# Merge preparation inside the attention stage, marks in place of barriers, and the last 16 latent tokens in the MLP window before them

### What is the reference?

```
mod = silu(c) @ w_ada + b_ada          # shift1, scale1, gate1, shift2, scale2, gate2
h = rmsnorm(x) * (1 + scale1) + shift1
q, k, v, u, g = split(h @ w_in)
o = rmsnorm(diff_attention(q, k, v)) ; attn_out = o @ w_attn_proj
cv = silu(layernorm(dwconv31(glu(u)))) ; conv_out = cv @ w_conv_proj
merged = sigmoid(g[:1024]) * attn_out + sigmoid(g[1024:]) * conv_out
x = x + gate1 * (merged @ w_out)
h = rmsnorm(x) * (1 + scale2) + shift2
up = dwconv3(h @ w_up)                 # width 3 along the tokens, 2 x 2816 channels
x = x + gate2 * ((silu(up[:2816]) * up[2816:]) @ w_down)
y = rmsnorm(x) * w_final_norm
```

### What was edited?

Part 1, modulation: the product has the 2 condition columns as its stationary side and 512 columns of w_ada as the moving one; the two rows are copied and turned back into columns by 16 small transposes.

Part 2, attention to merge: the first group's loads are issued 70 steps before the end of attention, its squares, sums, statistics, variance and root run inside attention, and the gates of its first two steps follow the last attention step. TensorE, ScalarE and VectorE only leave a mark at the ends of attention and of merge and go on; SyncE and GpSimd still wait.

Part 3, merge: the root of the next group moves from step 3 to step 4 on ScalarE.

Part 4, merge to MLP: GpSimd issues the loads of the up weights as soon as the last output product has been read, ahead of its wait.

Part 5, MLP: the eighth window takes 526 tokens, 510 in the tiles as before and 16 (17 columns) in tiles and PSUM banks of their own.

```diff
 def p0_tensor(nc, k):
     for i in range(4):
         T.wait_ge(k.ld_wa[i], 16)
+        mm_group(T, rows[i][0:2, :], [(c.scT[:, kk, :], b.wa[i][:, kk, :]) for kk in range(8)]).then_inc(k.mod_mm, 1)
+    for i in range(4):
+        T.wait_ge(k.mod_row, i + 1)
         for jj in range(4):
-            last = mm_group(T, pmod[:, i * 4 + jj, :], [(b.wa[i][:, kk, jj * 128:(jj + 1) * 128], c.scT[:, kk, :]) for kk in range(8)])
+            j = 4 * i + jj
+            last = T.transpose(out=p.pb[:, 2 * j:2 * j + 2], in_=b.modrow[0:2, j * 128:(j + 1) * 128], identity=c.identf[0:2, 0:2])
...
+def phase_mark(eng, k):
+    eng.drain().then_inc(k.phase_done, 1)
...
 def p2_side():
+        if n == NSTEP - 10:
+            out.append(("ln", 0, 0, [n]))
+            out.append(("ln", 1, 0, [n]))
...
 def p2_gpsimd(nc, k):
+        if u == len(units) - 4:
+            G.wait_ge(k.macc_done, 128)
+            p3_channel_sums(nc, k, 0)
+            p3_square_sums(nc, k, 0)
...
 def p2_sync(nc, k):
+        if n == NSTEP - 70:
+            for i in range(2):
+                Y.wait_ge(k.st_cv[i], 16 * 2)
+                Y.wait_ge(k.st_on[i], 16 * 31)
+            mg = k.merge
+            Y.dma_start(out=mg.cvo[:], in_=k.cv_scr[:, :, 0:512].rearrange("c p t -> p c t")).then_inc(k.ld_cvo, 16)
...
 def p2_tensor(nc, k):
+        elif kind == "ln":
+            if g == 0:
+                T.wait_ge(k.cs_done, 3)
+                last = T.matmul(px[:], lhsT=c.onesf[:], rhs=k.p3.lnv[:], start=True, stop=True)
+            else:
+                T.wait_ge(k.ss_done, 3)
+                last = T.matmul(px[:], lhsT=c.onesf[:], rhs=k.p3.sq[:, 0, :], start=True, stop=True)
...
+        if kind == "ln":
+            T.wait_ge(k.side_mm, m + 1)
+            T.drain().then_inc(k.st_mm, 1)
...
+        if n == NSTEP + 1:
+            p3_gates(nc, k, 0)
+            p3_gates(nc, k, 1)
-    phase_end(T, k, 2)
+    phase_mark(T, k)
...
 def p2_scalar(nc, k):
-    phase_end(S, k, 2)
+        if n == NSTEP - 40:
+            p3_squares(nc, k, 0)
+    p3_root(nc, k, 0)
+    phase_mark(S, k)
...
 def p3_scalar(nc, k):
             if g + 1 < NG:
-                if d == 3:
-                    root(g + 1)
+                if d == 4:
+                    p3_root(nc, k, g + 1)
...
 def p4_windows():
-    for a in range(0, TS, 510):
-        W = min(510, TS - a)
-        r0, r1 = max(a - 1, 0), min(a + W + 1, TS)
+    for a in range(0, TS - 510, 510):
+        W = 510 if a + 1020 <= TS else TS - a
+        r0 = max(a - 1, 0)
+        r1 = min(max(a + W + 1, r0 + 512), TS)
...
+def p4_wup_loads(nc, k):
+    G.wait_ge(k.x1_gate, 8 * NG)
+    for i, (j0, j1) in enumerate(wup_chunks()):
+        G.dma_start(out=b.wup[:, j0 - NPRE:j1 - NPRE, :, :], in_=k.wup_scr[j0:j1].rearrange("j p k n -> p j k n")).then_inc(k.ld_wu[i], 16)
...
 def p3_gpsimd(nc, k):
+    p4_wup_loads(nc, k)
     phase_end(G, k, 3)
...
+def p4_extra(b, j, half):
+    return (b.pD[half][:, 0:17] if j % 2 == 0 else b.pT[half][:].rearrange("p k n -> p (k n)").bitcast(F32)[:, 0:17])
...
 def p4_tensor(nc, k):
+    T.wait_ge(k.x1_gate, 8 * NG)
...
-                mm_group(T, pp[:, 0:N], [(wup_tile(k, j, kk, half), b.h2T[:, kk, 0:N]) for kk in range(8)]).then_inc(k.up_mm, 1)
+                last = mm_group(T, pp[:, 0:N], [(wup_tile(k, j, kk, half), b.h2T[:, kk, 0:N]) for kk in range(8)])
+                if w[3] > 512:
+                    if j == 0:
+                        T.wait_ge(k.x2_gate, 2 * p4_out(wi)[0][0])
+                    last = mm_group(T, p4_extra(b, j, half), [(wup_tile(k, j, kk, half), b.h2X[:, kk, :]) for kk in range(8)])
+                last.then_inc(k.up_mm, 1)
```

More of the change, by code:

```diff
@@ L277, in p0_vector @@
     V.tensor_copy(out=c.colsA[:], in_=p.pa[:, 0:NROWS_A]).then_inc(k.cols_dve, 1)
-    V.wait_ge(k.mod_mm, 1)
+    rows = (p.pq, p.pk, p.pv, p.pmod)
+    for i in range(4):
+        V.wait_ge(k.mod_mm, i + 1)
+        V.tensor_copy(out=b.modrow[0:2, i * 512:(i + 1) * 512], in_=rows[i][0:2, :]).then_inc(k.mod_row, 1)
+    V.wait_ge(k.mod_mm, 5)
     V.wait_ge(k.cols_dve, 2)
-    pmod = p.pmod[:, 0:32].rearrange("p (j s) -> p j s", s=2)
+    pmod = p.pb[:, 0:32].rearrange("p (j s) -> p j s", s=2)
     for s in range(2):
@@ L706, in p2_side @@
             owed = 0.0
+        if n == NSTEP - 10:
+            assert cur is None and not work
+            out.append(("ln", 0, 0, [n]))
+            out.append(("ln", 1, 0, [n]))
     assert cur is None and not work and not pending
@@ L911, in p2_sync @@
                 load_prompt((q0 - TS) // TP + 1)
[L912 to L915, removed]
+    Y.drain().then_inc(k.phase_done, 1)
     for i in range(2):
@@ L1123, in take_side @@
         V.wait_ge(k.side_mm, m + 1)
-        if kind == "row":
+        if kind == "ln":
+            if g == 0:
+                p3_mean(nc, k, 0, px[:])
+            else:
+                p3_variance(nc, k, 0, px[:])
+            V.drain().then_inc(k.side_free[m % 2], 1)
+        elif kind == "row":
             V.tensor_tensor(out=row_dst(g, 1), in0=px[:], in1=b.brow[:], op=ALU.add).then_inc(k.side_free[m % 2], 1)
@@ L1207, in alloc_p3 @@
     b.wg, b.wap, b.wcp, b.cvo = m.wg, m.wap, m.wcp, m.cvo
+    b.sq = sb("sq", [128, 4, 512], F32)
+    b.cvT = [sb(f"cvT{i}", [128, 4, 512], BF16) for i in range(2)]
     b.hTw = [m.hTw[0], sb("hTw1", [128, 8, 512], BF16)]
     b.onTw = [m.onTw[0], sb("onTw1", [128, 4, 512], BF16)]
-    b.wout = sb("wout", [128, 8, D], BF16)
-    b.sg = [sb(f"sg{i}", [128, 2, 512], F32) for i in range(2)]
-    b.sq = sb("sq", [128, 4, 512], F32)
     b.lnv = sb("lnv", [128, 512], F32)
@@ L1218, in alloc_p3 @@
     b.tmp = [sb(f"tmp3_{i}", [128, 512], F32) for i in range(2)]
-    b.cvT = [sb(f"cvT{i}", [128, 4, 512], BF16) for i in range(2)]
+    b.sg = [sb(f"sg{i}", [128, 2, 512], F32) for i in range(2)]
+    b.wout = sb("wout", [128, 8, D], BF16)
     b.t1 = [sb(f"t1_{i}", [128, 512], F32) for i in range(2)]
@@ L1222, in alloc_p3 @@
     b.mergedT = [sb(f"mergedT{i}", [128, 8, 512], BF16) for i in range(2)]
+    b.live = sb.at
     b.xt = [sb(f"x3t{i}", [128, D], F32) for i in range(2)]
     b.x1t = [sb(f"x1t{i}", [128, D], F32) for i in range(2)]
-    b.pst = [ps(f"pst{i}", [128, 512], F32) for i in range(2)]
     b.pG = [ps(f"pG{i}", [128, 512], F32) for i in range(2)]
@@ L1229, in alloc_p3, with p3_gates @@
     b.pM = [ps(f"pM{i}", [128, 512], F32) for i in range(2)]
+    b.pst = [ps(f"pst{i}", [128, 512], F32) for i in range(2)]
     return b
+def p3_gates(nc, k, n):
+    T, b, g, d = nc.tensor, k.p3, n // 8, n % 8
+    if d == 0:
+        T.wait_ge(k.ld_h[g % 2], 16 * (g // 2 + 1))
+    for half in range(2):
+        if n == 0:
+            for i in range(4):
+                T.wait_ge(k.ld_w[i], 32)
+        if n >= 1:
+            T.wait_ge(k.sg_done, 2 * (n - 1) + half + 1)
+        c0 = half * D + d * 128
+        mm_group(T, b.pG[half][:], [(b.wg[:, kk, c0:c0 + 128], b.hTw[g % 2][:, kk, :]) for kk in range(8)]).then_inc(k.gate_mm, 1)
@@ new lines, in p3_channel_sums, with p3_square_sums @@
+def p3_channel_sums(nc, k, g):
+    G, b = nc.gpsimd, k.p3
+    G.wait_ge(k.ld_cvo, 16 * (g + 1))
+    if g >= 1:
+        G.wait_ge(k.st_mm, 2 * g)
+    G.tensor_tensor(out=b.lnv[:], in0=b.cvo[:, 0, :], in1=b.cvo[:, 1, :], op=ALU.add).then_inc(k.cs_done, 1)
+    for i in range(2):
+        G.wait_ge(k.cs_done, 3 * g + i + 1)
+        G.tensor_tensor(out=b.lnv[:], in0=b.lnv[:], in1=b.cvo[:, 2 + i, :], op=ALU.add).then_inc(k.cs_done, 1)
+def p3_square_sums(nc, k, g):
+    G, b = nc.gpsimd, k.p3
+    for i in range(3):
+        G.wait_ge(k.sq3_done, 4 * g + i + 2)
+        if i:
+            G.wait_ge(k.ss_done, 3 * g + i)
+        G.tensor_tensor(out=b.sq[:, 0, :], in0=b.sq[:, 0, :], in1=b.sq[:, 1 + i, :], op=ALU.add).then_inc(k.ss_done, 1)
@@ new lines, in p3_squares, with p3_root @@
+def p3_squares(nc, k, g):
+    S, b = nc.scalar, k.p3
+    S.wait_ge(k.ld_cvo, 16 * (g + 1))
+    if g >= 1:
+        S.wait_ge(k.st_mm, 2 * g)
+    for cc in range(4):
+        S.activation(out=b.sq[:, cc, :], in_=b.cvo[:, cc, :], func=AF.Square).then_inc(k.sq3_done, 1)
+def p3_root(nc, k, g):
+    S, b = nc.scalar, k.p3
+    S.wait_ge(k.var_done, 4 * g + 4)
+    if g >= 1:
+        S.wait_ge(k.nrm_done, 8 * g)
+    S.activation(out=b.rstd[:], in_=b.var[:], func=AF.Ln).then_inc(k.rstd3_done, 1)
+    S.wait_ge(k.rstd3_done, 2 * g + 1)
+    S.activation(out=b.rstd[:], in_=b.rstd[:], func=AF.Exp, scale=-0.5).then_inc(k.rstd3_done, 1)
@@ new lines, in p3_mean, with p3_variance @@
+def p3_mean(nc, k, g, pst):
+    V, b = nc.vector, k.p3
+    if g >= 1:
+        V.wait_ge(k.nrm_done, 8 * g)
+    V.tensor_scalar(out=b.mean[:], in0=pst, scalar1=1.0 / 512, scalar2=None, op0=ALU.mult).then_inc(k.var_done, 1)
+    V.wait_ge(k.var_done, 4 * g + 1)
+    V.tensor_tensor(out=b.msq[:], in0=b.mean[:], in1=b.mean[:], op=ALU.mult).then_inc(k.var_done, 1)
+def p3_variance(nc, k, g, pst):
+    V, b = nc.vector, k.p3
```

(113 more changed lines are left out.)

145 lines of the change are left out of this document (78 added, 67 removed).

### What did one profiled run look like?

One profiled execution on the slowest core, in us unless ns is written; L12 is line 12 of the kernel. 1 busy time (PEld: TensorE's weight loads), 2 busy tenths in 40 slices (PEclk: granted clock), 3 DMA queues, 4 the chain that ended last, 5 costly groups with the idle time before them and its releaser, 6 DMA issues.

```text
span 3610.9 us, 76575 instructions; the slowest of 8 cores (3577.4 to 3610.9 us)
## 1 busy us (share of the span) xinstructions
PE 3412.3 (94%) x26912; PEld 1823.2 (50%) x26912; DVE 1681.4 (47%) x2940; ACT 2208.3 (61%) x3286; POOL 887.1 (25%) x957
## 2 busy tenths in 40 slices
PE   7999989999999999997899999889999999998898
PEld 6555455655666666664344444334444444444443
DVE  0655223433333433332354444356677566765665
ACT  1666678988898998997443333335555555553543
POOL 0000000110101110001334344333333333333233
PEclk9999999999999999998899999989999999998899
DMA  9555655564435343212333333261111121111011
GB/s 191 151 144 154 188 133 82 101 118 76 75 73 102 63 88 76 51 34 56 100 100 125 96 123 105 92 234 65 53 37 63 61 68 41 42 54 55 30 59 42
DMA packets 258748, 325.20 MB, mean 90 GB/s; under 512 B 87006, under 2 KB 195386, under 8 KB 257610
## 3 DMA queue, kind: packets, MB, share of 16 engines
q1 hardware_dynamic: 194218, 272.58, 25.4%
q0 software_dynamic: 64160, 47.71, 9.3%
HBM read 258.72 MB, written 110.80 MB: 102 GB/s over the span
## 4 chain that ended last, share of the span: by engine, by line
PE 65%; ACT 9%; POOL 8%; issue 8%; DVE 6%; DMA 3%; ACTq 0%; SPq 0%; POOLq 0%; DVEq 0%
PE pO L977 16%; PE pD L1784 10%; PE pS L959 9%; PE pG L55 7%; POOL actT L1752 6%; PE pM L55 3%; PE pa L55 3%; PE pb L55 3%; ACT ta L1829 3%; ACT ta L1841 3%; ACT PT L1064 2%; PE pX L1000 2%; PE pq L55 2%; PE pk L55 2%; PE pv L55 2%
## 5 line engine op out<-in xcount | busy, mean ns | idle before, releaser
L1064 ACT ACTIVATE PT<-pS 128x1024 bf16<-128x1024 f32 x1168 | 1091.0, 1054 | 122.0 <-PE pS L959 117.8
L977 PE MATMUL pO<-Vh,PT 128*128 128x129 bf16 x8192 | 657.5, 222 | 11.5 <-issue 5.3
L977 PEld LDWEIGHTS pO<-Vh,PT 128*128 128x128 bf16 x8192 | 474.1, 98 | 239.1 <-issue 233.8
L959 PE MATMUL pS<-qTt,kTh 64*128 64x256 bf16 x4096 | 406.4, 275 | 5.1 <-issue 2.2
L1784 PE MATMUL pD<-wdn,actT 128*128 128x512 bf16 (+2 forms) x1804 | 401.0, 381 | 3.9 <-POOL actT L1752 3.9
L1841 ACT ACTIVATE ta<-pa,colsC 128x510 f32<-128x510 f32 (+2 forms) x242 | 157.2, 650 | 396.8 <-POOL actT L1752 307.0
L1752 POOL TENSOR_TENSOR actT<-ta,tb 128x510 bf16<-128x510 f32 (+2 forms) x242 | 284.0, 1174 | 471.0 <-ACT ta L1829 387.4
L1897 DVE SCALAR_TENSOR_TENSOR ta<-pa,colsC,ta 128x510 f32<-128x510 f32 (+2 forms) x484 | 339.1, 701 | 111.7 <-ACT ta L1841 71.4
L55 PE MATMUL pa<-h2T,wup 128*128 128x512 bf16 (+2 forms) x1672 | 365.9, 360 | 15.5 <-DVE tb L1897 13.3
L55 PE MATMUL pb<-h2T,wup 128*128 128x512 bf16 (+2 forms) x1672 | 365.9, 360 | 2.2
L1897 DVE SCALAR_TENSOR_TENSOR tb<-pb,colsC,tb 128x510 f32<-128x510 f32 (+2 forms) x484 | 337.7, 698 | 29.1 <-DVE tb L1897 2.3
(11 more groups left out here) (182 smaller groups left out, 4172.0 us busy)
## 6 DMA issues: line engine op xcount, KB each, us to landing
xt<-xs SPq DMA_DIRECT2D x40, 512.0 KB, 5.2
x3t<-xs SPq DMA_DIRECT2D x40, 512.0 KB, 5.3
x_scr<-x1t SPq DMA_DIRECT2D x40, 512.0 KB, 2.9
xh<-x_scr SPq DMA_DIRECT2D x39, 512.0 KB
xc<-gluT_scr SPq DMA_DIRECT2D x128, 135.0 KB, 3.4
wr<-w_ada SPq DMA_DIRECT2D x8, 2048.0 KB, 9.4
xr<-x_scr SPq DMA_DIRECT2D x32, 512.0 KB
y<-x SPq DMA_DIRECT2D x32, 512.0 KB, 2.7
```

The source lines that it names most:

```text
L959: last = T.matmul(b.pS[n % 2][:, a, t * QB:(t + 1) * QB], lhsT=keys(u, 2 * s + t)[a * 64:(a + 1) * 64, :], rhs=b.qTt[u % 4][a * 64:(a + 1) ...
L977: last = T.matmul(b.pO[:, a, qc * VW:qc * VW + 129], lhsT=b.PT[n % 4][:, a * 512 + t * QB + qc * 128:a * 512 + t * QB + (qc + 1) * 128], r ...
L1064: S.activation(out=b.PT[n % 4][:], in_=b.pS[n % 2][:].rearrange("p a q -> p (a q)"), func=AF.Exp, scale=0.125).then_inc(k.exp_done, 1)
```

### What were the times without the change?

| what | value |
|---|---|
| time, median of 3 runs | 3613.29 us (3607.53 to 4026.14) |
| profiled execution, time and span | 3612.48 us, 3610.9 us |
| busy: TensorE, ScalarE, VectorE, GpSimd | 94%, 61%, 47%, 25% |
| projections begin / last attention product / first merge projection pA | 80.3 / 1686.5 / 1723.3 us |
| TensorE idle before the first MLP product, ended by the barrier | 8.7 us |
| modulation product pmod, 256 records of 128x2, f32 | 54.9 us busy |
| down products of the 16-token window, second half (22) | 4.92 us |
| VectorE idle until the final-norm row has landed | 13.3 us |

### What happened to the run time?

Run time went down by 2.5%.

The changed kernel is faster: its time over the time before is 0.9754 (95% interval 0.9726 to 0.9782), with executions of 3519.1, 3521.0 and 3524.7 us against 3607.5 to 3613.3. Both sides also had executions in which the cores of one die ran 3 to 12% longer at a lower clock; with them the median of the changed kernel is 3581.6 us, above the range that was predicted, and every comparison here leaves them out. The profiled execution took 3520.96 us with a span of 3519.2 us, on core 6, from which all rows of the changed kernel are unless another core is named; every core's granted clock stands at 0.982 to 0.986 (before 0.974 to 0.978).

A forecast was written before the change was run, and what follows sets the result against it. TensorE was taken to set the time almost everywhere (94% busy), so only its idle stretches and work taken from it count. Terms: -27 - 28 + 3 - 23 - 3 - 4 = -82 us, giving 3531 us, range 3515 to 3560.

The forecast's parts named there:

- the moved root: Merge stage: pG's waits for ScalarE's sigmoid, 29.9 us, mostly go with the LayerNorm root one step later; -27 us.
- the 16 tokens: MLP's last window: 56.7 us become 44 17-column products at 0.48 us, 21 us, and 44 down products; -23 us kept of -25.
- the opening: Modulation product in rows instead of columns, partly hidden behind the weight loads; -4 us.
- the entry into the MLP: Merge to MLP: VectorE still waits for the final-norm row, loaded behind the barrier; -3 us.
- Attention to merge: Last pO to first pB, 44 us: with preparation ahead of attention's end, pB comes at about 1703; -28 us.
- +3 inside attention: Attention stage: squares on ScalarE, two f32 products and drains cost about +3 us.

### Why was the prediction right in direction and wrong in its steps?

The prediction said 3531 us (3515 to 3560), and the changed kernel took 3519 to 3525 us, 0.9754 of before. That its total is close is luck. Its terms for the moved root (21 us), the 16 tokens (9) and the opening (6) were too small, and a gain of 20 us had no term, some 55 us in all; on the other side the entry into the MLP was forecast 32 us too well, with the wrong sign, the first merge group lost 14 us, and some 4 us are spread over the rest. The step that failed outright is the entry into the MLP, from the last output product of the merge stage to the first product of the fourth chunk of up products: forecast -3 us, measured +28.9.

The main cause of the gain is the place of one instruction pair in ScalarE's order. The LayerNorm root of the next group stood in step 3 of each merge group, ahead of the sigmoid that TensorE's gate products need, and waited there for VectorE's variance. Moved to step 4 it lets the sigmoid through. With the root put back alone the merge stage took 48.0 us more, 631.1 instead of 583.1. Second comes the MLP window of 16 tokens, 32.0 us by putting it back alone; third the earlier start of the first merge group, 25.1 us, of which 19.2 stayed when the barrier was put back; fourth, in no term of the prediction, a load of 128 rows in place of 127, 19.7 us.

**Merge, root one step later, forecast -27.** The mechanism was right and the term was mis-sized: -48. The forecast counted the nine waits of TensorE for ScalarE's sigmoid, 29.9 us, and not what a wait does to the products behind it. In the kernel before, core 3, one wait of 3.1 us, the step after it, then the next step (us, busy us of TensorE, its weight loads, VectorE, ScalarE and GpSimd, granted clock, DMA share, GB/s):

```profile
1877.80:1880.90 3.10, 0.00 (x0) 0.00 (x0) 2.41 (x4) 2.98 (x5) 0.94 (x1) 0.98 0.12 49
1880.90:1886.20 5.30, 5.24 (x17) 2.05 (x18) 0.96 (x2) 1.00 (x2) 0.00 (x0) 0.69 0.00 0
1886.20:1893.00 6.80, 6.80 (x33) 3.13 (x32) 4.56 (x5) 4.96 (x6) 3.65 (x2) 1.00 0.00 0
```

Behind the wait the granted clock was 0.69 over 5.3 us, a mixture of its two levels of 1.2 and 2.4 GHz, and the sixteen gate products took 5.2 us instead of 3.45. So each wait of 3.3 us cost 5.0 (3.3 and 1.75) to 5.3 us (48.0 over nine). The trace of before had both signs of it: a mean of 398 ns for the gate products beside 379 to 383 for the others of the stage, and gate groups of 5.2 us in the chain.

**Attention to merge, forecast -28 and +3 inside attention.** Right in both: from the last attention product to the first pB, the projection of the convolution output, 42.1 us became 17.0, -25.1 (on core 3, which the forecast read, 44.5 became 17.0), and attention itself took 3.1 us more (3.1 to 7.0 in the six kernels of the experiments, which have the same attention). What the forecast did not ask is what the earlier start would collide with. The convolution tile of the second group took 19.1 us to land beside the load of the output weights, and TensorE waited 12 us in the first group. With those weights loaded later the tile landed in 6.6 us and the merge stage was 7.1 us shorter. With the barrier put back at the end of attention and the first gates behind it, the merge stage began 5.9 us later and was 5.6 us shorter, so in this kernel running on past the barrier earned nothing, and the preparation ahead of the end earned all; whether it would with the late tile mended, no run tests. By the Trainium skill, "DMA: Bandwidth & Descriptors", section "Queues, rings and completion order", each DMA engine takes turns between the queues that have work for it, packet by packet. The two times of the tile, 19.1 us beside the large load on another queue and 6.6 without it, agree with that.

**The last 16 tokens, forecast -23.** Right in mechanism, too small: -32. The forecast took the 17-column products at 0.48 us for eight, as they stood in their own window. There the granted clock was 0.50, which is 1.2 GHz, behind a wait of 5.5 us and with TensorE half idle. In the eighth window, where wide products keep TensorE busy and the clock stands at 1.00, a group of eight took 0.21 us, and the first four groups of the small window, still at 1.00, had taken 0.20. The 44 groups so cost 9 us instead of 21. That would make -37; some 5 us were taken back, and TensorE's waits in the eighth window come to 4.8 us on core 3 (before 0.4). As in the merge stage, the forecast did not ask at which clock the products run behind a wait, and at which without one.

**Merge to MLP, forecast -3.** Wrong in sign: +28.9 us. The forecast named VectorE's wait for the final-norm row, which SyncE loads behind the barrier, and took the barrier itself as it was. It did not ask what the seven up-weight loads, now issued ahead of GpSimd's drain and mark, would do to it. They are what held it: the drain between the last load's issue and the mark took until the loads had landed, some 28 us. So the row was loaded 33 us after the first of the seven issues, and TensorE waited 36.7 us for VectorE. With the mark set ahead of the loads the row was loaded 4 us after the first issue, and the entry took 25.4 us instead of 50.2 (21.4 before the change). Whoever puts a load ahead of a drain has to ask what the drain waits for.

**The 127 rows, not forecast.** The table of windows was changed so that the first one reads 512 rows instead of 511. In the kernel before, the fourth input tile had 127 rows, its load took 24.6 us and TensorE waited 20.0 us in the last steps of the merge stage; that wait was in the trace and the new row count in the diff, and the prediction has no term for either. With 511 rows alone put back the load took 25.7 us and the merge stage 19.7 us more. By the Trainium skill, "DMA: Bandwidth & Descriptors", section "Why a DMA increments its semaphore by 16 and not by 1", a transfer over 127 partitions goes through one DMA engine and one over 128 through sixteen. The trace agrees: while the 127 rows were alone on their way, the mean share of the 16 DMA engines was 0.06, one sixteenth, at 25 GB/s.

**The modulation in rows, forecast -4.** Too small: the first projection product began 10.3 us earlier on cores 0 to 3. No run takes this part alone. A quarter of the product takes 7.0 to 10.0 us on TensorE instead of 13.7, and TensorE waits 12.0 us for the third of the four slices of w_ada, which bounds what the shorter products can earn.

What the runs took apart closes roughly: -48.0 for the root, -19.7 for the 127 rows and some 14 us of wait (12.05) and slow products behind it (6.05 us for sixteen instead of 3.45) in the first group make -53.7, and the merge stage measured -53.2. Of those 14, the late tile explains 7.1 by its own run; the rest is an inference.

### What carries over to other kernels?

A wait of some 3 us on TensorE can cost more than its length, since the products behind it run at a lower clock: here 5.0 to 5.3 us for 3.3. A product's time read where TensorE mostly waits (0.48 us here) need not hold where it is busy (0.21). Before an issue of DMAs is moved ahead of a drain or a mark, look at who waits for that mark; the issue may take 5 us and the drain 28. And where a tile's row count falls from 128 to 127 by a boundary condition, read a row more than needed.

### What did the runs show of the hardware that was not expected?

- GpSimd's drain behind seven DMA issues ended with the landing of the loads: issue over at 2292.3 us, DMA engines busy until about 2318, mark at 2320.2; on all eight cores the load behind the mark was issued 0.4 to 0.5 us after the last of the seven had landed. In the kernel before, with the drain ahead of the issue, TensorE's wait at the barrier was 8.7 us.
- 127 rows of 4 KB took 24.6 and 25.7 us to land, 128 rows at most 7.1; alone on their way the 127 rows kept 0.06 of the 16 DMA engines busy, at 25 GB/s.
- Eight 17-column products took 0.20 to 0.21 us at a granted clock of 1.00, between 512-column ones or behind each other, and 0.48 us at 0.50.
- In the first MLP window with the mark set first, the granted clock was 0.84 for 18 us with TensorE busy all the time (core 3; 0.84 to 0.88 on cores 0 to 3). In the kernel before it stood at 1.00 at that place, core 3, with the DMA engines as busy (1.00 of their time), and in the changed kernel at 1.00 too. Why is open; no run tests it.
